# Larger weight loads into the same ring, a finer tail, and two state stores on another queue

### What does this kernel compute?

```python
def swiglu(h, w_in, w_out):
    gate, up = jnp.split(h @ w_in, 2, axis=-1)
    return (jax.nn.silu(gate) * up) @ w_out

for l in range(2):
    x = x + 0.5 * swiglu(rmsnorm(x, norm_g[l, 0]), ffn_w_in[l, 0], ffn_w_out[l, 0])
    h = rmsnorm(x, norm_g[l, 1])
    if l == 0:      # conv heads: h @ mix_w_in, two causal convolutions, @ mix_w_out
        m, ha, hb = conv_heads_mixer(h, ...)       # ha, hb: new conv states
    else:           # causal pooling over windows 2, 4, 8, 16
        m, hp = pool_mixer(h, ...)                 # hp: new pool state
    x = x + m
    x = x + 0.5 * swiglu(rmsnorm(x, norm_g[l, 2]), ffn_w_in[l, 1], ffn_w_out[l, 1])
y = rmsnorm(x, final_norm_g)
```

### What was edited?

The 2 MB unit and the ring of nine stay, and so does the order of the stream. A load may now take several consecutive units that don't wrap around the ring: one unit for the first two after the opening load, two (4 MB) for units 3 to 12, one for units 13 to 35, three (6 MB) for units 36 to 68, and one for unit 69. A load waits for the last of the units that it overwrites, and PE waits for a whole load. The chunk at column 272384 is the first of the last 6 MB load, which ends at column 284672. Landings are counted on 12 semaphores in turn instead of one per ring unit. The last three units come in 13 pieces of 2048 down to 256 columns instead of 14 of 1024 down to 256. The stores of `new_c` and `old_c` move from SyncE's queue to ScalarE's, and all the state stores wait for the eighth piece, which ends 1536 columns before the end (before: the eleventh, which ends 1024 columns before it). In the last norm one wait of DVE moves ahead of the inverse.

```diff
-RING, SLOT = 9, 2 * PAIR
+UNIT, RING = 2 * PAIR, 9
+LANDINGS = 12
...
-LOAD_AT = [0, *range(PAIR, CHUNK_AT[-1] + 1, SLOT)]
-LOADS = len(LOAD_AT) - 1
-SPARE_LOAD = LOAD_AT.index(CHUNK_AT[SPARE_CHUNK])
-TAIL_LOADS, TAIL_PIECES = 3, 11
-TAIL = LOADS - TAIL_LOADS
-TAIL_AT = [LOAD_AT[TAIL] + n * 2 * HALF for n in range(TAIL_PIECES)]
-TAIL_AT += [CHUNK_AT[-1] - n * RIGHT for n in (8, 4, 2, 0)]
-STORES_AFTER = TAIL_PIECES - 1
+SPARE_AT, END = CHUNK_AT[SPARE_CHUNK], CHUNK_AT[-1]
+TAIL_UNITS = 3
+TAIL_BEGIN = END - TAIL_UNITS * UNIT
+NARROW = CHUNK_AT[A_BASE] - 4 * UNIT, CHUNK_AT[LATE_FFN_BASE[1]] - 4 * UNIT
+EARLY_UNITS, LATE_UNITS = 2, 3
+
+
+def units_at(column, unit):
+
+    if column < PAIR + 2 * UNIT or NARROW[0] <= column < NARROW[1] or column >= TAIL_BEGIN:
+        return 1
+    room = NARROW[0] - column if column < NARROW[0] else TAIL_BEGIN - column
+    return min(EARLY_UNITS if column < NARROW[0] else LATE_UNITS, RING - unit % RING, room // UNIT)
+
+
+def plan():
+
+    loads, column, unit = [(0, 0, 1)], PAIR, 1
+    while column < END:
+        if column == SPARE_AT:
+            loads.append((column, None, 1))
+        else:
+            loads.append((column, unit, units_at(column, unit)))
+            unit += loads[-1][2]
+        column += loads[-1][2] * UNIT
+    return loads
+
+
+PLAN = plan()
+LOADS = len(PLAN)
+LOAD_AT = [column for column, _, _ in PLAN] + [END]
+SPARE_LOAD = LOAD_AT.index(SPARE_AT)
+TAIL = LOAD_AT.index(TAIL_BEGIN)
+TAIL_PIECES = (2048, 2048, 1536, 1024, 1536, 1024, 768, 768, 512, 256, 256, 256, 256)
+TAIL_AT = [TAIL_BEGIN + sum(TAIL_PIECES[:n]) for n in range(len(TAIL_PIECES) + 1)]
+STORES_AFTER = len(TAIL_PIECES) - 6
...
-def used_with(i):
-
-    return next(c for c in range(CHUNKS) if CHUNK_AT[c + 1] >= LOAD_AT[i + 1]) + 1
+def used_for(unit):
+
+    i = next(i for i in range(LOADS) if i != SPARE_LOAD and PLAN[i][1] <= unit < PLAN[i][1] + PLAN[i][2])
+    end = PAIR if i == 0 else LOAD_AT[i] + (unit + 1 - PLAN[i][1]) * UNIT
+    return next(c for c in range(CHUNKS) if CHUNK_AT[c + 1] >= end) + 1
...
-                if i != SPARE_LOAD and ring_order(i) >= RING:
-                    sp.wait_ge(w_used, used_with(ring_load(ring_order(i) - RING)))
+                column, unit, n = PLAN[i]
+                if i != SPARE_LOAD and unit + n > RING:
+                    sp.wait_ge(w_used, used_for(unit + n - 1 - RING))
...
-                fetch(LOAD_AT[i], LOAD_AT[i + 1]).then_inc(w_landed[load_slot(i)], 16)
+                fetch(LOAD_AT[i], LOAD_AT[i + 1]).then_inc(w_landed[i % LANDINGS], 16)
...
-            sp.wait_ge(hist_c_landed, 32)
-            for h in range(2):
-                sp.dma_start(a["old_c"][h], hist_c[h * ROWS + STEP:h * ROWS + HC, :]).then_inc(stored, 16)
-            sp.wait_ge(h_ready, 1)
-            sp.dma_start(a["new_c"], h_c[:, :]).then_inc(stored, 16)
...
+            act.wait_ge(tail_landed[STORES_AFTER], 16)
+            act.wait_ge(h_ready, 1)
+            act.dma_start(a["new_c"], h_c[:, :]).then_inc(stored, 16)
+            act.wait_ge(hist_c_landed, 32)
+            for h in range(2):
+                act.dma_start(a["old_c"][h], hist_c[h * ROWS + STEP:h * ROWS + HC, :]).then_inc(stored, 16)
             act.wait_ge(w_used, CHUNKS)
...
-                        pe.wait_ge(w_landed[load_slot(i)], 16 if i == SPARE_LOAD else 16 * (ring_order(i) // RING + 1))
+                        pe.wait_ge(w_landed[i % LANDINGS], 16 * (i // LANDINGS + 1))
...
+            dve.wait_ge(x2g_ready, 4)
             inverse(FINAL_NORM)
-            dve.wait_ge(x2g_ready, 4)
```

More of the change, by code:

```diff
@@ L150 @@
 CHUNK_AT = [sum(chunk_cols(c) for c in range(n)) for n in range(CHUNKS + 1)]
-LOAD_AT = [0, *range(PAIR, CHUNK_AT[-1] + 1, SLOT)]
-LOADS = len(LOAD_AT) - 1
-SPARE_LOAD = LOAD_AT.index(CHUNK_AT[SPARE_CHUNK])
-TAIL_LOADS, TAIL_PIECES = 3, 11
-TAIL = LOADS - TAIL_LOADS
-TAIL_AT = [LOAD_AT[TAIL] + n * 2 * HALF for n in range(TAIL_PIECES)]
-TAIL_AT += [CHUNK_AT[-1] - n * RIGHT for n in (8, 4, 2, 0)]
-STORES_AFTER = TAIL_PIECES - 1
-assert LOAD_AT[-1] == CHUNK_AT[-1] and LOAD_AT[TAIL] == TAIL_AT[0]
+SPARE_AT, END = CHUNK_AT[SPARE_CHUNK], CHUNK_AT[-1]
[26 more added lines that the diff above has]
+STORES_AFTER = len(TAIL_PIECES) - 6
+assert TAIL_AT[-1] == END and {*LOAD_AT[TAIL:]} <= {*TAIL_AT}
 GAP = P
@@ L201, in place @@
     i = load_of(column)
-    return load_slot(i) * SLOT + column - LOAD_AT[i]
+    unit = RING if i == SPARE_LOAD else PLAN[i][1] % RING
+    return unit * UNIT + column - LOAD_AT[i]
 def build(nc, a):
@@ L212, in sem @@
             return ctx.enter_context(nc.semaphore(name))
-        w = sb("w", [P, (RING + 1) * SLOT])
+        w = sb("w", [P, (RING + 1) * UNIT])
         par = sb("par", [P, PARAMS])
@@ L252, in build @@
         rows = sb("rows", [2 * LATE_ROWS, HALF + LATE_ROWS * P])
-        spare_room = w[:, RING * SLOT:(RING + 1) * SLOT]
+        spare_room = w[:, RING * UNIT:(RING + 1) * UNIT]
         spread = [spare_room[:, i * HALF:(i + 1) * HALF] for i in range(LATE_ROWS)]
@@ L314, in half_cols @@
             return slice(h * HALF // 2, (h + 1) * HALF // 2)
-        w_landed = [sem(f"w_landed{i}") for i in range(RING + 1)]
+        w_landed = [sem(f"w_landed{i}") for i in range(LANDINGS)]
         x_landed, par_landed, rows_landed = sem("x_landed"), sem("par_landed"), sem("rows_landed")
```

### What does the profiler show before the change?

How to read it: one execution, slowest core, us unless ns; L and a number is a source line. 1 busy time by engine, 2 the same in 40 slices (tenths; PEclk the granted TensorE clock), 3 DMA queues, 4 the chain that set the end, 5 groups by cost and what they waited for, 6 DMA issues and landing times.

```text
span 466.7 us, 5899 instructions; the slowest of 8 cores (464.6 to 466.7 us)
## 1 busy us (share of the span) xinstructions
PE 366.1 (78%) x2346; PEld 185.0 (40%) x2346; DVE 62.1 (13%) x199; ACT 68.4 (15%) x187; POOL 15.0 (3%) x26
## 2 busy tenths in 40 slices
PE   2988989899996799997787676676876686946695
PEld 2732326899992343332222221222322421322344
DVE  1300101110158921000000100000001300000001
ACT  2100001200175342111110010000200110000201
POOL 1000000000024400000000000000000000000000
PEclk9999999999997889999988899989889998999999
DMA  7999999999999999999999999999999999999995
GB/s 212 328 337 351 342 340 341 336 350 345 340 338 345 352 334 340 339 345 340 354 340 343 343 347 344 340 343 355 341 344 344 345 345 347 345 315 345 324 342 179
DMA packets 13538, 156.13 MB, mean 335 GB/s; under 512 B 1548, under 2 KB 2444, under 8 KB 4552
## 3 DMA queue, kind: packets, MB, share of 16 engines
q1 hardware_dynamic: 13004, 154.95, 97.1%
q10 hardware_dynamic: 508, 0.80, 0.6%
HBM read 154.85 MB, written 0.91 MB: 334 GB/s over the span
## 4 chain that ended last, share of the span: by engine, by line
DMA 52%; PE 28%; SPq 9%; issue 3%; DVE 3%; ACT 2%; another core or an unknown queue 1%; DVEq 0%; ACTq 0%
DMA w_sb<-stream 52%; PE psum L740 15%; SPq L389 9%; PE psum L712 8%; ACT hidden_room_sb L550 2%; PE psum L685 1%; DVE taps_sum_sb L1073 1%; PE psum L660 1%; DVE taps_sum_sb L1068 0%; PE psum L826 0%; PE psum L734 0%; PE psum L900 0%; PE psum L642 0%; DVE norm_room_sb L975 0%
## 5 line engine op out<-in xcount | busy, mean ns | idle before, releaser
L740 PE MATMUL psum<-w_sb,norm_room_sb 128*64 128x512 f32 (+2 forms) x640 | 141.3, 586 | 45.1 <-DMA w_sb<-stream 39.5
L740 PEld LDWEIGHTS psum<-w_sb,norm_room_sb 128*64 128x64 f32 x640 | 49.2, 144 | 127.3 <-issue 121.7
L740 PE MATMUL psum<-w_sb,hidden_room_sb 128*64 128x512 f32 x176 | 47.4, 683 | 15.6 <-DMA w_sb<-stream 15.3
L685 PE MATMUL psum<-w_sb,norm_room_sb 128*32 128x512 f32 (+1 forms) x576 | 53.8, 522 | 6.5 <-DMA w_sb<-stream 6.4
L712 PE MATMUL psum<-hidden_room_sb,w_sb 128*128 128x96 f32 x352 | 39.7, 275 | 0.0
L712 PEld LDWEIGHTS psum<-hidden_room_sb,w_sb 128*128 128x128 f32 x352 | 39.5, 192 | 0.4 <-issue 0.4
L685 PEld LDWEIGHTS psum<-w_sb,norm_room_sb 128*32 128x32 f32 x576 | 20.8, 109 | 38.1 <-issue 35.5
L740 PEld LDWEIGHTS psum<-w_sb,hidden_room_sb 128*64 128x64 f32 x176 | 15.3, 156 | 45.7 <-issue 45.7
L1135 DVE SCALAR_TENSOR_TENSOR w_sb<-psum,r_sb,norm_room_sb 128x512 f32<-128x512 f32 (+1 forms) x9 | 6.4, 706 | 159.9 <-PE psum L740 123.6
L900 PE MATMUL psum<-w_sb,hidden_room_sb 128*64 128x128 f32 (+2 forms) x182 | 21.9, 377 | 5.9 <-DMA w_sb<-stream 5.9
L660 PE MATMUL psum<-x_room_sb,w_sb 128*128 128x96 f32 x96 | 13.3, 301 | 8.9 <-DVE x_room_sb L960 8.7
(11 more groups left out here) (111 smaller groups left out, 135.9 us busy)
## 6 DMA issues: line engine op xcount, KB each, us to landing
w_sb<-stream SPq DMA_DIRECT2D x70, 2048.0 KB, 48.5
w_sb<-stream SPq DMA_DIRECT2D x13, 512.0 KB, 31.0
x_gains_sb<-x_gains ACTq DMA_DIRECT2D x1, 404.0 KB, 7.1
w_sb<-stream SPq DMA_DIRECT2D x1, 256.0 KB, 16.9
w_sb<-stream SPq DMA_DIRECT2D x2, 128.0 KB, 15.3
new_c<-h_c_sb SPq DMA_DIRECT2D x1, 256.0 KB
new_a<-ext_a_sb SPq DMA_DIRECT2D x1, 220.0 KB
par_sb<-par ACTq DMA_DIRECT2D x1, 192.0 KB, 12.8
```

The lines of the kernel that those rows point to most:

```text
L685: mm = pe.matmul(psum[s * GROUP:(s + 1) * GROUP, EARLY_BANK[t] + g, 0:2 * width], xn[:, k, g * GROUP:(g + 1) * GROUP], weights(c, at + 2 * ...
L740: mm = pe.matmul(psum[half_rows(h), b, 0:rhs[h].shape[-1]], lhs[h], rhs[h], start=start, stop=stop)
```

### What were the times without the change?

| | |
|---|---|
| median of 3 runs | 469.52 us (469.39 to 470.01) |
| profiled execution | 468.7 us, span 466.7 us on the slowest core, 464.6 to 466.7 on all |
| mean granted TensorE clock of the cores | 0.878 to 0.956 |
| PE busy | 366.1 us, 78% of the span |
| DVE, ACT, POOL busy | 62.1, 68.4, 15.0 us |
| stream queue | 154.95 MB, 97.1% of 16 engines' span |
| HBM read | 154.85 MB, 334 GB/s over the span |
| loads of 2 MB | 70, median 48.5 us from issue to landing |
| loads of 0.5, 0.25, 0.125 MB | 13, 1, 2 |

### What was predicted before the run?

The prediction took the kernel as bound by its weight stream. PE ending last (+2.9 us), fewer loads (-1.9 us) and the stores and moved wait (about 0) gave +1.0 us on 469.52, so 470.5 us, range 466.8 to 473.2.

### Faster or slower?

Change in run time: +0.91%.

The changed kernel takes 473.86 us (median; 473.15 to 475.0) against 469.54 us (469.11 to 470.01) for the kernel before: slower by 0.91%, ratio 1.0091 with a 95% interval of 1.0080 to 1.0101. The profiled execution took 473.78 us, with spans from 467.9 to 471.9 us.

What follows compares the result with a forecast made beforehand.

Steps and rivals of the forecast that it cites:

- the place: End of the kernel: PE, no longer the stream, ends last, starting its last chunks only at the last 6 MB landing: +2.9 us.
- the gain of the stream through fewer loads: Weight stream: 27 loads fewer, at 0.07 us each if the cost is per load, save 1.9 us.
- PE's work behind the landing: After the last 6 MB landing at 436.88 us: 27.8 us of PE work, ending at 464.7 us against 461.76 us.
- The subtraction of 0.35 us for the final statistic: In the sum of PE's work behind the last 6 MB landing: 0.35 us taken off for the final statistic.
- the stores and the moved wait: Stores at ScalarE and the moved wait: off the path, since y is stored last anyway; about 0.
- The rival: Stream gains over 1%, 4 us or more, and PE clears its backlog sooner: 467.3 us; faster by over 0.2% had chance 0.33.

### Why was the prediction wrong?

**The outcome and its main cause.** The kernel became 4.3 us slower (473.86 against 469.54 us) because the last 6 MB load keeps PE from starting on the last stretch of its work until it has landed, at about 436 us, and because PE then does this work at a lowered clock. The stream has 24 us left at that point (four units of 6.1 us). The work is 25.3 us at full clock and took 30.9 us on the slowest core. That it is this load: with it alone cut into three of 2 MB the kernel took 469.21 us, ratio 0.9994 to the kernel before; with nothing but that load joined in the kernel before it took 474.75 us, ratio 1.0111; with 4 MB in its place, 470.91 us. It is the position that costs: ten more loads of 6 MB and five of 4 MB in the middle cost nothing that could be measured. That the clock makes the loss is read from the traces and was not tried by a run of its own: from the landing to PE's end the eight cores took 28.3 to 30.9 us, and time multiplied by the granted clock is 25.2 to 25.5 us on every one of them, as in the kernel with nothing but that load joined. At full clock PE would have ended at about 436.3 + 25.3 = 461.6 us (an estimate from these numbers), where it ended at 461.76 us in the kernel before. In the two profiled executions PE's end moved by 5.4 us on the slowest core and the time by 5.1 us, a little more than the medians.

**Right: the place.** It was forecast that PE, no longer the stream, would end last, with its final matmuls starting from the landing of that load. The profile shows it: the last wait for the stream ends at 436.27 us and PE then works 30.9 us in one piece, on the slowest core. The direction was forecast as slower as well, but by 1.0 us with the time 470.5 us and at most 473.2 us, and it is 473.86 us. Two terms of the sum failed, and the second of them hides two errors.

**Wrong: the gain of the stream through fewer loads, put at 1.9 us.** It came from a tail of 0.5 MB pieces that moved 333 GB/s against 345 in mid-span, taken as a cost per load. Nothing of it was measured. From 300 to 400 us the stream moved 344 to 345 GB/s on the eight cores before and 343 to 346 with loads of 6 MB, and the landing that PE waits for came at 434.5 to 436.8 us on the eight cores, against 434.5 to 436.9 us on the seven where the wait for the same column can be read in the kernel before. With the loads of 4 MB, from 60 to 120 us, it even moved a little less, 335 to 339 GB/s against 341 to 344 before, which the landing at 436 us does not show any more. Nor did larger pieces speed up the tail: with all loads of 2 MB and tail pieces of up to 1 MB, the stretch from 437 to 450 us still moved only 324 to 334 GB/s, as before (327 to 334). The queue held several loads at a time (48.5 us from issue to landing, 6 us apart), so a cost per load, if there is one, can be hidden behind the others; that this is the reason was not tried. The Trainium skill, HBM Reference, section Specifications (TRN2), gives an effective 358 GB/s for each core when its neighbour streams too. The 343 to 346 GB/s here, with 2 MB as with 6 MB loads, lie just under that; no run here leaves the neighbour idle.

**Wrong: PE's work behind the landing, put at 27.8 us.** It took 30.9 us on the slowest core, so PE ended at 467.18 us instead of 464.7 us. Two errors stand against each other in this term. The amount was too large: 27.8 us was the sum of busy times of a PE that stops for every load, and in one piece the same work is 25.3 us at full clock. Part of the difference is seen in the kernel before: an entry of 16 matmuls counts 2.80 us (430.76 us), but the next one begins 2.61 us after its start; the rest was not broken down. And the clock was left out of the sum: the forecast took the 1.00 of a PE that waits for each load for that of a PE that works without a break, and named the clock only as a reason for a wider range. This missing term is 5.6 us. Half of it, 2.8 us, comes from the first 5.7 us behind the landing, at a mean clock of 0.51, for the clock had fallen to 0.50 in the wait of 4.73 us; the other 2.8 us come from the 0.81 of the last 15 us. In the kernel before, 24.9 us passed on its slowest core from the same landing to PE's end, at 1.00 all the way: 21.0 us of them busy and 3.8 us waits for the stream. The five chunks that now come behind the landing would nearly fit into these waits, at 0.4 us more; the clock makes up the rest of the 6.0 us. A kernel with filler matmuls in PE's waits, meant to isolate the clock's share, took 484.20 us because the filler ran past the landings; but there too the same work took 30.9 us, all at 0.81.

**Luck.** That the direction was forecast rightly owes something to the amount that was too large. With 25.3 us in place of 27.8 us and the clock left out, PE's end would have come out 0.4 us later instead of 2.9 us, and with the gain of 1.9 us the sum would have said faster. The subtraction of 0.35 us for the final statistic was also a slip: it stands at 462.37 us, outside the stretches that were added up.

**Right: the stores and the moved wait.** They were put at about 0. With the new tail pieces and stores and all loads of 2 MB the kernel took 468.87 us, ratio 0.9989 (0.9976 to 1.0002), so they cost nothing and their gain isn't clear of noise. The early loads of 4 MB are free as well: without them, 473.65 us.

**The rival.** It was that a gain of over 1% in the stream, and a PE that works its backlog off sooner than its busy sum says, bring the time down to 467.3 us. The stream gained nothing, and where the large loads stayed in but the last, the time was that of the kernel before. The second half of it was true, 25.3 us at full clock against a sum of 27.8 us, but the clock took back more than that.

### What carries over to other kernels?

When a kernel is bound by a stream and the consumer has a fifth of its time to spare, the size of a load is free in the middle and not at the end: from the landing of each load, add up the consumer's whole remaining work and hold it against the stream still to come, and let the size shrink before the first exceeds the second. Add up that work at the clock that the engine is granted behind a long wait and in work without a break, not at the one seen while it waits briefly for each load. Here 25.3 us at full clock became 30.9 us, and that was the loss. To compare work across clocks, multiply the time of an unbroken stretch by its granted clock; a sum of the busy times of an engine that stops and starts comes out too large, here 27.8 us for 25.3 us. And look at the clock in short stretches: a mean of 0.81 was 0.50, 1.00 and 0.81 in turn. Before booking a gain for fewer, larger transfers, look whether the queue was ever empty; with several in flight all the time, 27 fewer loads gained nothing here.

### What did the runs show of the hardware?

TensorE's granted clock fell in work without waits. It was 1.00 (2.4 GHz) from 437 to 462 us on all eight cores when PE waited for loads of 2 MB and was busy for 21.3 of 25 us (core 0). It was 0.84 in the same stretch where a backlog kept PE busy for all of it, and 0.81 through 43 us of unbroken work with the filler. The same matmuls, 16 entries of 128x384, took 2.80 us at 1.00 and 3.38 us at 0.81. The Trainium skill, TensorE: Matmul & The Clock Gate, section Seeing it yourself, tells of a limiter that takes a die to 13/16 of its clock once three of its cores run dense matmuls; 13/16 is 0.8125, and the trace agrees with that level. No run here shows how many cores it takes.

Long waits lower it too, and further, to 0.50 (1.2 GHz). In the changed kernel PE waited for 3.17 to 5.04 us ahead of the last 6 MB landing, and on all eight cores the clock was 0.50 from 437 to 438 us, just behind it. The first 32 matmuls took 6.80 to 8.36 us there, against 6.53 us where the clock was 0.81 throughout. In the kernel before with the one 6 MB load PE idled for 12.82 us on core 3, and the clock was 0.50 from 430 to 442 us. Not every wait of about 3 us does it: in the kernel before, 3.10 us on core 0 left the clock at 1.00, while on core 4 it was 0.50 from 436 to 442 us, with a wait of 2.91 us just before.

A low clock costs time only where PE has no waits left to give up. On that core 4 of the kernel before PE had a mean clock of 0.79 from 437 to 450 us and still ended at 460.60 us, 1.2 us ahead of core 0, whose clock was 1.00.
